# Expert layers: one gather of 8 KB double rows a slot, a ring of eight, and all weighted sums on TensorE

## The chip, the cores and the metric

The kernel runs on one core of one Trainium2 chip. The metric is device time in microseconds (us), from the start to the end of one execution. The engines are TensorE (PE; PEld is its loading of weights), VectorE (DVE), ScalarE (ACT), GpSimd (POOL) and SyncE (SP), each with its own queue of instructions, and 16 DMA engines that all queues share.

## What is computed

Two layers of a hybrid backbone run over 256 context and 512 latent tokens of width 1024. Each layer mixes tokens (attention, two kinds of scans) and then applies PEER, a layer of very many small experts. Only PEER is touched here. Each token has 8 heads, each head picks 16 of 16384 experts, and each expert is one row of a table u and one row of a table v:

```python
def block(tb):                        # tb: 128 tokens
    q = (tb @ w_q).reshape(128, 8, 2, 128)
    s = jnp.einsum('thpd,hpnd->thpn', q, keys)
    top_s, top_i = lax.top_k(s, 16)
    ...                               # 256 sums of pairs a head, top 16 of them: best_s, idx
    gate = jax.nn.softmax(best_s, -1)
    u = jnp.take(u_tab, idx, axis=0)
    act = jax.nn.gelu(jnp.einsum('td,thkd->thk', tb, u), approximate=False)
    v = jnp.take(v_tab, idx, axis=0)
    return jnp.einsum('thk,thkd->td', gate * act, v)
```

All of it is float32. The result goes through a gate, a residual and a layer norm.

## The kernel before

Both layers run as a row of stages: projections, attention, scans, the outflow stage, then `peer_stage`. Layer 0 has six tiles of 128 tokens in `peer_stage`, layer 1 has four (latent tokens only). A tile has 128 slots (8 heads by 16 experts), one expert for each of its tokens in a slot.

For slot n, POOL issues an indirect DMA (`gather_row`, L2013) that reads one row of `peer_u` for each of the 128 tokens, 4 KB each, 512 KB in all, into one of the 12 places of `ring`. DVE multiplies it with the tile's tokens `tb` and sums along the row (`dot`, L2382), which gives one number per token in `raw`. After 16 dots (BATCH) ACT applies GELU to 16 columns (L2339), and DVE multiplies them with the gates (L2400) into `wts`. 32 slots later (LAG), a second gather brings the row of `peer_v`. For three slots of four, ACT makes a diagonal matrix of the weights (`make_diag`, L2349), and PE multiplies it with the row and adds up in PSUM (L2312). One `matmul` on 512 float32 columns stands as two instructions in the trace, so a slot has four. For each fourth slot (`by_vector`, SHARE) DVE does the weighted sum itself, in `y` (L2394, the first of a tile L2391). `row_order` alternates u and v gathers; a place of the ring is reused when `dots_done`, `pe_used` or `dve_used` says that its reader is through.

Beside this, each tile's work prepares the routing of the next tile at fixed steps k of its 128: DVE normalizes its tokens (k = 6, 8), PE transposes them (L2054, k = 10), computes the queries in four groups of 32 matmuls (`route_queries`, L2070, from k = 14 each 8 steps) and the scores in four groups (L2082), ACT copies both out of PSUM (L2106, L2115), and DVE searches the top 16 in 33 steps (`route_step`, the tables in `routes`). The end of tile p - 1 (`post_first`, `post_last`: gate, residual, norm) is done in tile p at k = 35 and 37. What each engine does is thus an order written out by hand, step by step, and the engines meet in semaphores.

## Time and profile before

| | us |
|---|---|
| median of 3 runs (lowest, highest) | 6380.04 (6367.16, 6404.33) |
| the profiled execution, whole | 6375.46 |
| its span, first to last instruction | 6373.7 |
| expert stage of layer 0, first gather to last sum | 1376 to 3641 |
| expert stage of layer 1 | 4845 to 6348 |
| busy in the span: PE, DVE, POOL, ACT | 4538.3, 3922.2, 3166.6, 1126.1 |

The profile is that of one execution. In the view of windows each row is a stretch, with the busy time of each engine, the number of its instructions, the clock that TensorE was granted as a share of 2.4 GHz, the mean busy share of the 16 DMA engines and what they moved. In the view of the DMA queues, queue 0 carries POOL's transfers, queue 1 SP's and queue 10 ACT's; the share is the time of their packets against 16 engines over the stretch. A packet is one row of a transfer, or a completion.

### The profile page before, as it was taken

The page shows a single profiled execution, that of the slowest core. Times are in us where ns is not written, and L with a number is a line of the kernel's source. Part 1 is how long each engine was busy: PE and PEld are TensorE (multiplying, and loading weights), DVE is VectorE, ACT ScalarE, POOL GpSimd, SP SyncE. Part 2 cuts the span into 40 slices and gives each one's busy share as a digit, 9 for nine tenths or more (in the row PEclk, how much of TensorE's full clock was granted, in tenths as well). Part 3 has the DMA queues.
Part 4 walks back from the last instruction along what each step waited for, and adds up shares of the span by engine and source line. Part 5 has one row for each costly group of instructions (what it writes and reads, how often), then busy time and mean ns, then how long its engine had stood idle before and what let it go on. Part 6 is the DMA issues. An engine that isn't in the chain of part 4 may idle for free. (4 is left out here: it accounts for less than half of the span.)

```text
span 6373.7 us, 89454 instructions
## 1 busy us (share of the span) xinstructions
PE 4538.3 (71%) x34598; PEld 2593.9 (41%) x34598; DVE 3922.2 (62%) x7979; ACT 1126.1 (18%) x2637; POOL 3166.6 (50%) x3055
## 2 busy tenths in 40 slices
PE   6888799546676766767666687779965677676666
PEld 3445599433242422324222244459943233242222
DVE  2665434577677675867755456554458757677554
ACT  1333333001011110111110023333311101111100
POOL 0110122027777777777777501103204777777775
PEclk9998899878787988889888888879987888898888
DMA  7656421449999999999999876411146999999998
GB/s 260 233 174 221 158 62 44 174 149 353 369 345 361 367 362 356 367 367 358 352 371 368 326 261 214 141 57 51 47 158 232 358 359 352 357 360 353 370 376 321
DMA packets 570284, 1731.71 MB, mean 272 GB/s; under 512 B 106616, under 2 KB 178856, under 8 KB 565544
## 3 DMA queue, kind: packets, MB, share of 16 engines
q0 software_dynamic: 380160, 1384.97, 58.2%
q1 hardware_dynamic: 159624, 257.07, 11.7%
q10 hardware_dynamic: 30080, 83.96, 3.5%
q8 instruction: 277, 4.54, 0.3%
q14 instruction: 143, 1.17, 0.1%
HBM read 1642.85 MB, written 88.75 MB: 272 GB/s over the span
## 5 line engine op out<-in xcount | busy, mean ns | idle before, releaser
L2312 PE MATMUL pe_ps<-pe_ring,pe_diag 128*128 128x512 f32 x3840 | 2234.5, 729 | 1122.6 <-DMA pe_ring<-in_peer_v,ro_slot 1015.7
L2382 DVE SCALAR_TENSOR_TENSOR pe_ring<-pe_ring,ro_tb 128x1024 f32<-128x1024 f32 x1280 | 1563.2, 1226 | 1036.0 <-DMA pe_ring<-in_peer_u,ro_slot 969.9
L2013 POOL DMA_INDIRECT pe_ring<-in_peer_u,ro_slot x1280 | 1405.2, 1098 | 914.1 <-POOLq L2472 520.1
L2312 PEld LDWEIGHTS pe_ps<-pe_ring,pe_diag 128*128 128x128 f32 x3840 | 824.9, 231 | 2490.7 <-issue 2346.7
L2013 POOL DMA_INDIRECT pe_ring<-in_peer_v,ro_slot x1280 | 1438.1, 1123 | 520.6 <-issue 364.9
L906 PE MATMUL pp_ps<-pp_win,pp_uT 128*128 128x439 f32 (+6 forms) x1728 | 607.2, 511 | 31.0 <-issue 29.4
L2394 DVE SCALAR_TENSOR_TENSOR pe_y<-pe_ring,pe_wts,pe_y 128x1024 f32<-128x1024 f32 x310 | 398.1, 1284 | 108.3 <-DMA pe_ring<-in_peer_v,ro_slot 88.7
L906 PEld LDWEIGHTS pp_ps<-pp_win,pp_uT 128*128 128x128 f32 x1728 | 332.2, 198 | 292.0 <-issue 202.2
L1335 POOL TENSOR_TENSOR ch_m<-ch_at,ch_joins 128x256 f32<-128x256 f32 x288 | 204.0, 744 | 468.9 <-DVE ch_at L1629 468.9
L2339 ACT ACTIVATE pe_wts<-pe_raw 128x16 f32<-128x16 f32 x80 | 17.4, 218 | 2079.3 <-issue 1045.0
L2349 ACT ACTIVATE pe_diag<-c_ident,pe_wts 128x128 f32<-128x128 f32 x960 | 305.2, 390 | 337.8 <-issue 149.5
L873 POOL DMA_DIRECT2D gdcol_dram<-pp_cols_b x48 | 28.5, 600 | 575.6 <-DVE pp_x L1155 575.6
L2070 PE MATMUL pe_ps<-ro_tbT,peer_wq 128*128 128x128 f32 x2048 | 267.0, 287 | 49.4 <-issue 46.1
L2070 PEld LDWEIGHTS pe_ps<-ro_tbT,peer_wq 128*128 128x128 f32 x2048 | 254.1, 201 | 74.0 <-issue 69.9
L1326 POOL MEMSET ch_st<- 128x256 f32 x4 | 1.1, 311 | 467.1 <-POOLq L124 467.1
L1537 ACT ACTIVATE ch_xy<-ch_ps 128x512 f32<-128x512 f32 x240 | 143.7, 599 | 232.6 <-PE ch_ps L1350 232.5
L1676 DVE TENSOR_TENSOR ch_xt<-ch_xt,ch_ps 128x256 f32<-128x256 f32 x240 | 98.2, 418 | 134.4 <-PE ch_ps L1350 131.7
L1350 PE MATMUL ch_ps<-c_ident,ch_xt 64*64 64x64 f32 x3840 | 160.5, 219 | 1.6
L1350 PE MATMUL ch_ps<-c_ident,ch_nat 64*64 64x64 f32 x3456 | 129.1, 221 | 45.1 <-DMA ch_dec_in<-rwdec_dram 43.2
L1350 PE MATMUL ch_ps<-ch_xt,ch_m 64*64 64x64 f32 x3840 | 159.3, 218 | 0.6 <-issue 0.2
L1350 PE MATMUL ch_ps<-ch_xy 64*64 64x64 f32 x3840 | 142.0, 219 | 6.9 <-ACT ch_xy L1537 6.5
L1350 PEld LDWEIGHTS ch_ps<-c_ident,ch_xt 64*64 64x64 f32 x3840 | 138.1, 135 | 8.1 <-DVE ch_xt L1676 5.3
(361 smaller groups left out, 5245.3 us busy)
## 6 DMA issues: line engine op xcount, KB each, us to landing
pp_win<-in_w_in SPq DMA_DIRECT2D x24, 1756.0 KB, 11.6
at_aw<-in_w_ada SPq DMA_DIRECT2D x10, 4096.0 KB, 13.0
gd_dram<-pp_gout POOLq DMA_DIRECT2D x48, 448.0 KB, 8.8
ch_nat<-gd_dram SPq DMA_DIRECT2D x48, 448.0 KB, 4.0
pe_ring<-in_peer_u,ro_slot POOLq DMA_INDIRECT x1280
pe_ring<-in_peer_v,ro_slot POOLq DMA_INDIRECT x1280
peer_wq<-in_peer_wq ACTq DMA_DIRECT2D x2, 8192.0 KB, 33.5
rw_dram<-pp_out POOLq DMA_DIRECT2D x48, 320.0 KB, 6.1
```

Source lines behind the costliest of these rows:

```text
L873: pool.dma_start(s["gdcol"][tile * 2 + half, d].rearrange("b t m -> t b m"), cols_b[half * C:(half + 1) * C, :, 4 * d:4 * d + 4]).then_inc ...
L906: mm = pe.matmul(ps[:, RING_AT + r % 4, lo:hi], uT[:, k, i * P:(i + 1) * P], w[load % 2][:, k, lo:hi], start=(k == 0), stop=(k == KT - 1))
L1335: pool.tensor_tensor(by_pair(m[k][c % 2][:, lev]), by_pair(at[k][:]), over_pairs(joins[:, lev]), ALU.mult).then_inc(m_ready, 1)
L1350: mm = pe.matmul(out(*head), left(*head), right(*head), start=(i == 0), stop=(i == len(terms) - 1))
L1537: act.activation(xy[k][:], ps[:, B_BANK[k]], ACT.Copy).then_inc(xy_ready[k], 1)
L1676: v.tensor_tensor(xt[k][c % 2][:], xt[k][c % 2][:], ps[:, B_BANK[k], 0], ALU.subtract).then_inc(xt_ready[k], 1)
L2013: return pool.indirect_dma_start(dst, None, table, bass.IndirectOffsetOnAxis(ap=index, axis=0))
L2070: mm = pe.matmul(ps[:, banks[g % len(banks)], x * P:(x + 1) * P], r["wq"][:, k, hp * P:(hp + 1) * P], b["tbT"][:, k, :], start=(k == 0), s ...
L2312: mm = pe.matmul(ps[:, y_bank(p) + c, :], diag[:, d % DIAGS, :], ring[:, v_at[n] % RING, c * 512:(c + 1) * 512], start=(k == 0), stop=(k = ...
L2349: act.activation(diag[:, d % DIAGS, :], consts["ident"][:], ACT.Copy, scale=wts[p % 2][:, k:k + 1]).then_inc(diag_ready, 1)
L2382: v.scalar_tensor_tensor(row, row, 1.0, tb[p % 2][:], ALU.mult, ALU.mult, accum_out=raw[p % 2][:, k:k + 1]).then_inc(dots_done, 1)
L2394: v.scalar_tensor_tensor(y[:], row, w, y[:], ALU.mult, ALU.add).then_inc(dve_used, 1)
```

## The change

In the host's layout both tables become one, `peer_uv`, whose row of 8 KB holds an expert's u and v one behind the other. POOL issues one gather of 128 rows of 8 KB for a slot, in place of two. `ring` has 8 places of 8 KB a partition instead of 12 of 4 KB. LAG, BATCH, AHEAD and `row_order` are gone: each slot runs through dot (DVE), GELU of its one column, product with the gates and diagonal (all ACT), and weighted sum (PE), and only then frees its place. PE does all 128 sums of a tile. ACT waits for its own results between the three instructions of a slot. Eight diagonals are kept instead of 16.

The queries are issued one at a time (8 matmuls) at the steps QUERY_AT instead of 32 at a time; the scores, their copies, the search and the end of the former tile have other steps, and the end of the former tile is cut into six parts. The residual is loaded into `z` itself, after the store of the tile before, and `hres` is gone. The buffer `cand` of the search now lies in `sc`.

```diff
-RING = 12
-DIAGS = 16
-LAG = 32
-AHEAD = 8
-BATCH = 16
-STEPS_BEFORE = 6
-SHARE = 4
+RING = 8
+DIAGS = 8
...
-         "cand": sb("cand", [P, PH, TOPK, TOPK]), "best": sb("best", [P, PH, TOPK]), "pos": sb("pos", [P, PH, TOPK], U32),
+         "best": sb("best", [P, PH, TOPK]), "pos": sb("pos", [P, PH, TOPK], U32),
...
+    b["cand"] = b["sc"][:].rearrange("p a b -> p (a b)").rearrange("p (h k n) -> p h k n", h=PH, k=TOPK)
...
-def route_queries(pe, r, p, g):
+def route_query(pe, r, p, hp):
+
 
     b, q, ps, n, banks = r["b"], r["q"], r["ps"], p - r["first"], r["q_banks"]
-    if g == 0:
+    g, x = hp // 4, hp % 4
+    if hp == 0:
         pe.wait_ge(q["tbT_ready"], 2 * n + 2)
         if p == 0:
             pe.wait_ge(r["wq_in"], 16)
-    if 4 * n + g >= len(banks):
+    if x == 0 and 4 * n + g >= len(banks):
         pe.wait_ge(q["q_ready"], 4 * n + g - len(banks) + 1)
+    for k in range(KT):
+        mm = pe.matmul(ps[:, banks[g % len(banks)], x * P:(x + 1) * P], r["wq"][:, k, hp * P:(hp + 1) * P], b["tbT"][:, k, :], start=(k == 0), stop=(k == KT - 1))
+    if x == 3:
+        mm.then_inc(q["q_done"], 1)
...
+QUERY_AT = [19 + 8 * j // 3 for j in range(16)]
+SCORE_AT = [QUERY_AT[4 * g + 3] + 3 for g in range(4)]
+SEARCH_AT = {SCORE_AT[n // 4] + 2 + 2 * (n % 4): n for n in range(16)}
+SEARCH_AT.update({72 + 5 * n // 2: 16 + n for n in range(ROUTE_STEPS - 16)})
+EXPS_AT = 72 + 5 * 9 // 2 + 1
...
-        ring, diag = sb("ring", [P, RING, D]), sb("diag", [P, DIAGS, P])
+        ring, diag = sb("ring", [P, RING, 2 * D]), sb("diag", [P, DIAGS, P])
...
             def _(pool):
-                for at, (which, n) in enumerate(order):
-                    if which == "u" and n % SLOTS == 0 and n:
+                for n in range(N):
+                    if n % SLOTS == 0 and n:
                         pool.wait_ge(slot_ready, n // SLOTS)
-                    if at >= RING:
-                        old, m = order[at - RING]
-                        if old == "u":
-                            pool.wait_ge(dots_done, m + 1)
-                        elif by_vector(m):
-                            pool.wait_ge(dve_used, m // SHARE + 1)
-                        else:
-                            pool.wait_ge(pe_used, earlier(m) + 1)
+                    if n >= RING:
+                        old = n - RING
+                        pool.wait_ge(pe_used, old + 1)
                     k = n % SLOTS
-                    gather_row(pool, t["peer_u"] if which == "u" else t["peer_v"], ring[:, at % RING, :],
-                               slot[n // SLOTS % 3][:, k:k + 1]).then_inc(row_in[at % RING], 16)
-                pool.wait_ge(pe_used, N // SHARE * (SHARE - 1))
-                pool.wait_ge(dve_used, N // SHARE)
+                    gather_row(pool, t["peer_uv"], ring[:, n % RING, :], slot[n // SLOTS % 3][:, k:k + 1]).then_inc(row_in[n % RING], 16)
+                pool.wait_ge(pe_used, N)
...
                     if p:
-                        sp.wait_ge(z_ready, p)
-                    sp.dma_start(hres[:], s["h"][tiles[p]]).then_inc(res_in, 16)
+                        sp.wait_ge(stored, 16 * p)
+                    sp.dma_start(z[:], s["h"][tiles[p]]).then_inc(res_in, 16)
...
-                    if by_vector(n):
-                        return
-                    d = earlier(n)
-                    pe.wait_ge(diag_ready, d + 1)
-                    row_here(pe, v_at[n])
+                    pe.wait_ge(diag_ready, n + 1)
+                    row_here(pe, n)
                     for c in range(2):
-                        mm = pe.matmul(ps[:, y_bank(p) + c, :], diag[:, d % DIAGS, :], ring[:, v_at[n] % RING, c * 512:(c + 1) * 512],
-                                       start=(k == 0), stop=(k == SLOTS - 2))
+                        mm = pe.matmul(ps[:, y_bank(p) + c, :], diag[:, n % DIAGS, :], ring[:, n % RING, D + c * 512:D + (c + 1) * 512],
+                                       start=(k == 0), stop=(k == SLOTS - 1))
                     mm.then_inc(pe_used, 1)
 
-                for step in range(N + LAG):
+                for step in range(N):
                     p, k = step // SLOTS, step % SLOTS
-                    if step >= LAG:
-                        weigh(step - LAG)
+                    weigh(step)
                     if p + 1 < NT:
-                        if k == 10:
+                        if k == 16:
                             route_turn(pe, r, p + 1)
-                        if 14 <= k < 46 and k % 8 == 6:
-                            route_queries(pe, r, p + 1, (k - 14) // 8)
-                        if 19 <= k < 51 and k % 8 == 3:
-                            route_scores(pe, r, p + 1, (k - 19) // 8)
+                        if k in QUERY_AT:
+                            route_query(pe, r, p + 1, QUERY_AT.index(k))
+                        if k in SCORE_AT:
+                            route_scores(pe, r, p + 1, SCORE_AT.index(k))
...
-                def gelu(p, j):
-
-                    cols = slice(j * BATCH, (j + 1) * BATCH)
-                    act.wait_ge(dots_done, SLOTS * p + (j + 1) * BATCH)
-                    act.activation(wts[p % 2][:, cols], raw[p % 2][:, cols], ACT.Gelu).then_inc(gelu_done, 1)
-
-                def make_diag(n):
-
-                    if by_vector(n):
-                        return
-                    p, k, d = n // SLOTS, n % SLOTS, earlier(n)
-                    act.wait_ge(w_ready, n // BATCH + 1)
-                    if d >= DIAGS:
-                        act.wait_ge(pe_used, d - DIAGS + 1)
-                    act.activation(diag[:, d % DIAGS, :], consts["ident"][:], ACT.Copy, scale=wts[p % 2][:, k:k + 1]).then_inc(diag_ready, 1)
-
-                for step in range(N + LAG):
+                def weight(n):
+
+                    p, k = n // SLOTS, n % SLOTS
+                    col = slice(k, k + 1)
+                    act.wait_ge(dots_done, n + 1)
+                    act.activation(wts[p % 2][:, col], raw[p % 2][:, col], ACT.Gelu).then_inc(gelu_done, 1)
+                    act.wait_ge(gelu_done, n + 1)
+                    act.activation(wts[p % 2][:, col], wts[p % 2][:, col], ACT.Copy, scale=gates[p % 2][:, col]).then_inc(w_ready, 1)
+                    act.wait_ge(w_ready, n + 1)
+                    if n >= DIAGS:
+                        act.wait_ge(pe_used, n - DIAGS + 1)
+                    act.activation(diag[:, n % DIAGS, :], consts["ident"][:], ACT.Copy, scale=wts[p % 2][:, col]).then_inc(diag_ready, 1)
+
+                for step in range(N):
                     p, k = step // SLOTS, step % SLOTS
-                    n = step - LAG + AHEAD
-                    if 0 <= n < N:
-                        make_diag(n)
-                    if p < NT and k % BATCH == BATCH - 1:
-                        gelu(p, k // BATCH)
+                    weight(step)
+                    if p and k == 6:
+                        root(ymv, y_var, y_std, p)
...
-                    row = ring[:, u_at[n] % RING, :]
-                    row_here(v, u_at[n])
+                    row = ring[:, n % RING, 0:D]
+                    row_here(v, n)
                     v.scalar_tensor_tensor(row, row, 1.0, tb[p % 2][:], ALU.mult, ALU.mult, accum_out=raw[p % 2][:, k:k + 1]).then_inc(dots_done, 1)
 
-                def weigh(n):
-
-                    p, k, d = n // SLOTS, n % SLOTS, n // SHARE
-                    row, w = ring[:, v_at[n] % RING, :], wts[p % 2][:, k:k + 1]
-                    row_here(v, v_at[n])
-                    v.wait_ge(w_ready, n // BATCH + 1)
-                    if k == SHARE - 1:
-                        v.tensor_scalar(y[:], row, w, None, ALU.mult).then_inc(dve_used, 1)
+                def post(p, part):
+
+                    if part == 0:
+                        v.wait_ge(pe_used, SLOTS * (p + 1))
+                        v.wait_ge(gate_in, 16 * (1 + loads(p)))
+                        link(v.tensor_tensor(y[:], y_of(p), gate[:], ALU.mult))
+                    elif part == 1:
+                        v.wait_ge(res_in, 16 * (p + 1))
+                        link(v.scalar_tensor_tensor(z[:], z[:], ALPHA, y[:], ALU.mult, ALU.add))
+                    elif part == 2:
+                        ln_first(v, link, z, ystats, ymv, y_var)
+                    elif part == 3:
+                        ln_last(v, link, z[:], z[:], ymv, y_std, p + 1)
+                    elif part == 4:
+                        if p == 0:
+                            v.wait_ge(const_in, 32)
+                        link(v.tensor_tensor(z[:], z[:], g[:], ALU.mult))
...
-                routes = {24 + 2 * n: n for n in range(16)}
-                routes.update({57 + 3 * n: 16 + n for n in range(17)})
-                for step in range(N + LAG):
+                        v.tensor_tensor(z[:], z[:], bb[:], ALU.add).then_inc(z_ready, 1)
+
+                for step in range(N):
                     p, k = step // SLOTS, step % SLOTS
-                    if p < NT:
-                        dot(step)
-                    if k % BATCH == 2 and 0 < step < N + BATCH and step > BATCH:
-                        weights((step - 2) // BATCH - 1)
+                    dot(step)
+                    if p and 3 <= k < 6:
+                        post(p - 1, k - 3)
+                    if p and 7 <= k < 10:
+                        post(p - 1, k - 4)
                     if p + 1 < NT:
-                        if k == STEPS_BEFORE:
+                        if k == 11:
                             route_norm_first(v, link, r, p + 1)
-                        if k == STEPS_BEFORE + 2:
+                        if k == 13:
                             route_norm_last(v, link, r, p + 1)
-                        if k in routes:
-                            route_step(v, link, r, p + 1, routes[k])
-                    if p and k == LAG + 3 and p < NT:
-                        post_first(p - 1)
-                    if p and k == LAG + 5 and p < NT:
-                        post_last(p - 1)
-                    if step >= LAG and by_vector(step - LAG):
-                        weigh(step - LAG)
-                post_first(NT - 1)
-                post_last(NT - 1)
+                        if k in SEARCH_AT:
+                            route_step(v, link, r, p + 1, SEARCH_AT[k])
+                for part in range(6):
+                    post(NT - 1, part)
```

On PE the queries and scores of a tile's routing stand among the weighted sums. Before, in a tile of layer 0 (L2070 queries, L2082 scores, L2312 weighted sums, two matmuls a slot):

```order
L2070 MATMUL pe_ps<-ro_tbT,peer_wq 128x128 x32
L2312 MATMUL pe_ps<-pe_ring,pe_diag 128x512 x6
L2082 MATMUL pe_ps<-ro_keys,ro_qT 128x128 x4
L2312 MATMUL pe_ps<-pe_ring,pe_diag 128x512 x6
L2070 MATMUL pe_ps<-ro_tbT,peer_wq 128x128 x32
L2312 MATMUL pe_ps<-pe_ring,pe_diag 128x512 x6
L2082 MATMUL pe_ps<-ro_keys,ro_qT 128x128 x4
L2312 MATMUL pe_ps<-pe_ring,pe_diag 128x512 x6
```

After, the same place (L2066 queries, L2085 scores, L2290 weighted sums):

```order
L2290 MATMUL pe_ps<-pe_ring,pe_diag 128x512 x6
L2066 MATMUL pe_ps<-ro_tbT,peer_wq 128x128 x8
L2290 MATMUL pe_ps<-pe_ring,pe_diag 128x512 x4
L2066 MATMUL pe_ps<-ro_tbT,peer_wq 128x128 x8
L2290 MATMUL pe_ps<-pe_ring,pe_diag 128x512 x6
L2066 MATMUL pe_ps<-ro_tbT,peer_wq 128x128 x8
L2290 MATMUL pe_ps<-pe_ring,pe_diag 128x512 x6
L2066 MATMUL pe_ps<-ro_tbT,peer_wq 128x128 x8
L2290 MATMUL pe_ps<-pe_ring,pe_diag 128x512 x4
L2066 MATMUL pe_ps<-ro_tbT,peer_wq 128x128 x8
L2290 MATMUL pe_ps<-pe_ring,pe_diag 128x512 x2
```

The block of 32 query matmuls between sums is cut into four of 8, with two or three slots' sums (4 or 6 matmuls) between them, and a step now has a sum in each slot.

On ACT, before, in the same part of a tile (L2339 GELU of 16 columns, L2349 diagonals, L2106 and L2115 copies for the routing):

```order
L2349 ACTIVATE pe_diag<-c_ident,pe_wts 128x128 x3
L2115 ACTIVATE ro_sc<-pe_ps 128x512
L2349 ACTIVATE pe_diag<-c_ident,pe_wts 128x128
L2339 ACTIVATE pe_wts<-pe_raw 128x16
L2349 ACTIVATE pe_diag<-c_ident,pe_wts 128x128 x2
L2106 ACTIVATE ro_qT<-pe_ps 128x512
L2349 ACTIVATE pe_diag<-c_ident,pe_wts 128x128 x3
```

After (L2317 GELU, L2319 product with the gates, L2323 diagonal, L2118 copy of the scores):

```order
L2317 ACTIVATE pe_wts<-pe_raw 128x1
L2319 ACTIVATE pe_wts<-pe_wts,ro_gates 128x1
L2323 ACTIVATE pe_diag<-c_ident,pe_wts 128x128
L2118 ACTIVATE ro_sc<-pe_ps 128x512
L2317 ACTIVATE pe_wts<-pe_raw 128x1
L2319 ACTIVATE pe_wts<-pe_wts,ro_gates 128x1
L2323 ACTIVATE pe_diag<-c_ident,pe_wts 128x128
```

Each slot now has three instructions on ACT that hang on one another, where a slot had three quarters of a diagonal and a sixteenth of a GELU.

On POOL the alternation of `pe_ring<-in_peer_u` and `pe_ring<-in_peer_v` becomes a plain row of gathers from `in_peer_uv`, 768 in layer 0 and 512 in layer 1.

## Rows read from the trace of the kernel before

**Rows 1.** Windows: span, busy us (instructions) by engine, PEclk, DMA share, GB/s.
```profile
1376.00:3641.00 2265.00, 1524.00 (x3784) 676.84 (x3784) 1561.37 (x2934) 255.06 (x720) 1704.16 (x1536) 0.85 0.96 361
4845.00:6348.00 1503.00, 1007.99 (x2424) 440.89 (x2424) 1014.35 (x1877) 165.98 (x473) 1133.98 (x1019) 0.84 0.96 361
...
2526.00:2546.00 20.00, 15.70 (x51) 9.82 (x51) 8.54 (x15) 2.94 (x8) 8.68 (x10) 0.77 0.69 252
...
2000.00:2100.00 100.00, 63.45 (x105) 23.76 (x104) 63.17 (x91) 10.58 (x34) 78.97 (x70) 0.83 0.98 365
2100.00:2200.00 100.00, 77.71 (x319) 44.30 (x319) 66.07 (x134) 11.62 (x31) 73.64 (x70) 0.95 0.98 368
```

**Rows 2.** DMA queues, 1376 to 3641 us: packets, MB, share of 16 engines.
```profile
q0 software_dynamic: 221184, 805.40, 94.9%
```

**Rows 3.** DMA queues, 4845 to 6348 us.
```profile
q0 software_dynamic: 147415, 536.77, 95.4%
```

**Rows 4.** The chain that ended last, on the page, by engine.
```profile
POOL 13%; issue 4%; PE 3%; DMA 3%; DVE 0%; another core or an unknown queue 0%; ACT 0%; POOLq 0%; DVEq 0%
```

**Rows 5.** Line L2013, the gathers: duration ns min/median/max; POOL's idle time by releaser.
```profile
L2013 POOL DMA_INDIRECT pe_ring<-in_peer_u,ro_slot x1280: 936/942/1996, 1375.8 to 6293.2; - x183
...
  issue: 754.6, 2441
...
  PE pe_ps L2312: 109.5, 96
```

**Rows 6.** Costliest groups of the page: busy us, mean ns | idle before, releaser.
```profile
L2312 PE MATMUL pe_ps<-pe_ring,pe_diag 128*128 128x512 f32 x3840 | 2234.5, 729 | 1122.6 <-DMA pe_ring<-in_peer_v,ro_slot 1015.7
L2382 DVE SCALAR_TENSOR_TENSOR pe_ring<-pe_ring,ro_tb 128x1024 f32<-128x1024 f32 x1280 | 1563.2, 1226 | 1036.0 <-DMA pe_ring<-in_peer_u,ro_slot 969.9
L2013 POOL DMA_INDIRECT pe_ring<-in_peer_u,ro_slot x1280 | 1405.2, 1098 | 914.1 <-POOLq L2472 520.1
...
L2013 POOL DMA_INDIRECT pe_ring<-in_peer_v,ro_slot x1280 | 1438.1, 1123 | 520.6 <-issue 364.9
...
L2394 DVE SCALAR_TENSOR_TENSOR pe_y<-pe_ring,pe_wts,pe_y 128x1024 f32<-128x1024 f32 x310 | 398.1, 1284 | 108.3 <-DMA pe_ring<-in_peer_v,ro_slot 88.7
...
L2070 PE MATMUL pe_ps<-ro_tbT,peer_wq 128*128 128x128 f32 x2048 | 267.0, 287 | 49.4 <-issue 46.1
```

**Rows 7.** DMA queues, 20 to 40 us: plain loads of 4 KB rows.
```profile
q1 hardware_dynamic: 2113, 8.34, 101.7%
```

**Rows 8.** DMA queues, 1157 to 1187 us: queue 10 loads 8 KB rows of peer_wq.
```profile
q10 hardware_dynamic: 1040, 8.39, 67.4%
```

**Rows 9.** Timeline, 2516 to 2546 us: start, us, engine, [idle before].
```profile
2527.13 0.37 PE L2070 MATMUL pe_ps<-ro_tbT,peer_wq 128*128 128x128 f32 x1 [0.86 <-issue]
2529.22 0.37 PE L2070 MATMUL pe_ps<-ro_tbT,peer_wq 128*128 128x128 f32 x1 [1.72 <-issue]
...
2537.20 0.94 POOL L2013 DMA_INDIRECT pe_ring<-in_peer_v,ro_slot  x1 [8.61 <-PE pe_ps L2312]
```

**Rows 10.** Timeline of PE: one slot's sum, three in a row, six in a row.
```profile
2461.60 1.95 PE L2312 MATMUL pe_ps<-pe_ring,pe_diag 128*128 128x512 f32 x4 [2.07 <-DMA pe_ring<-in_peer_v,ro_slot]
...
2474.76 8.38 PE L2312 MATMUL pe_ps<-pe_ring,pe_diag 128*128 128x512 f32 x12 [6.13 <-DMA pe_ring<-in_peer_v,ro_slot]
...
6313.42 10.54 PE L2312 MATMUL pe_ps<-pe_ring,pe_diag 128*128 128x512 f32 x24 [0.29 <-DMA pe_ring<-in_peer_v,ro_slot]
```

**Rows 11.** Groups of DVE, layer 0's expert stage: a search step on 2048 columns.
```profile
L2172 DVE TENSOR_TENSOR ro_cand<-ro_posf,ro_iota 128x2048 f32<-128x2048 f32 x10 | 23.0, 2295 | 0.0
```

**Rows 12.** Groups of ACT, layer 0's expert stage: busy us, mean ns | idle before.
```profile
L2349 ACT ACTIVATE pe_diag<-c_ident,pe_wts 128x128 f32<-128x128 f32 x576 | 182.9, 390 | 181.8 <-issue 100.9 <-DVE pe_wts L2400 71.1 <-PE pe_ps L2312 5.6
L2339 ACT ACT_TABLE_LOAD x15 | 19.2, 1283 | 0.3
...
L2339 ACT ACTIVATE pe_wts<-pe_raw 128x16 f32<-128x16 f32 x48 | 10.4, 217 | 1235.0 <-issue 639.3 <-DVE pe_ring L2382 595.7
```

**Rows 13.** Timeline at the end of layer 1: the addition of y.
```profile
6348.56 1.23 DVE L2412 TENSOR_TENSOR pe_z<-pe_ps,pe_y 128x1024 f32<-128x1024 f32 x1 [0.38 <-PE pe_ps L2312]
```

77 lines of the change are left out of this document (17 added, 60 removed).

## The prediction

> **What bounds the kernel now.** I read the strips of busy tenths first. POOL and DMA are both high in two long stretches, the expert stage of layer 0 (1376 to 3641 us) and of layer 1 (4845 to 6348 us). Together they take 2265 + 1503 = 3768 us of the 6373.7 us span, and the diff touches the running order of nothing else. The windows view says what is scarce there: the DMA share is 0.96 in both, with PE busy 67%, DVE 69 and 67%, POOL 75% and ACT 11% [rows 1]. The DMA view says what fills it: queue 0, the gathers, holds the engines 94.9% and 95.4% of the time, 2149 + 1434 = 3583 us [rows 2, 3]. Layer 0 has 6 x 128 = 768 slots with two gathers each, so 196,608 rows of 4 KB and 16 completion packets for each of 1536 gathers, which is exactly the 221,184 packets listed. Layer 1 has 131,072 rows. One row thus costs 3583 x 16 / 327,680 = 175 ns of one DMA engine, completions included. A slot (u and v) costs 2.80 us of full DMA time and takes 3768 / 1280 = 2.94 us.
>
> The chain of waits gives POOL 13% of the span and DMA 3% [rows 4]. POOL's instruction has a median of 0.94 us but a mean of 1.10 and 1.12 us, and 754.6 / 2441 = 0.31 us lie between two [rows 5, 6]. At the median, POOL would issue a pair in 2.5 us, and the rest up to 2.94 us lies inside the instruction. It is lengthened where nothing is asked of POOL, which I read as the DMA queues pushing back. So POOL is next behind DMA, by about 15%, and the chain runs through it because it goes at DMA's pace.
>
> **The change, part by part.**
> (a) Rows of 8 KB. Bytes stay the same; starts of rows, completions and POOL instructions halve. The trace has no 8 KB gather, so I bound it by nearest rows. Plain loads of 4 KB rows: 20 us x 1.017 x 16 / (8.34 MB / 4096) = 160 ns each [rows 7]. Plain loads of 8 KB rows: 30 us x 0.674 x 16 / (8.39 MB / 8192) = 316 ns each [rows 8]. Size alone is then worth 320 to 316, about 1%. A gathered row costs 175 - 160 = 15 ns more than a plain one. If that is paid once a row, an 8 KB row costs 316 + 15 = 331 ns against 350 for two, 5.4% less, or 3583 x 0.054 = 193 us. If it is paid by the byte, it costs 346 ns, 1.1% less, or 39 us. I take 336 ns, two thirds of the way to the first: u and v of an expert are now one place in memory and half as many scattered places are visited, but the plain rows show that size does little by itself. 4.0% of 3583 us is **-143 us**. If the 15 ns went altogether (316 ns), it would be -348 us, which I hold unlikely. Were there any loss from the larger row, the plain 8 KB loads, no slower per byte beside a second queue, would have to mislead.
>
> Whole stretches show what the engines can move: the gathers run at 361 GB/s [rows 1], the plain loads of rows 7 and 8 at 8.34 MB in 20 x 1.017 us and 8.39 MB in 30 x 0.674 us, 410 and 415 GB/s [rows 7, 8]. The Trainium skill (DMA: Bandwidth & Descriptors, Where 436 GB/s comes from) puts the HBM side's limit at about 358 GB/s for a core; by it (a) would be 0 in place of -143, the far end of rival A, and the plain loads' 410 GB/s speak against it.
>
> (b) POOL. 1280 of 2560 gathers go. POOL needs 0.94 + 0.30 = 1.24 us a slot if an 8 KB row is one descriptor, 2.5 us if it were two, both below 2.7. It leaves the path. It also refills the queues fast after a dip. Between 2526 and 2546 us the DMA share was 0.69 [rows 1], since PE, with gaps of 0.9 to 1.7 us between the matmuls of a query group, held a ring slot for which POOL waited 8.6 us [rows 9]. That dip cost 20 x (0.96 - 0.69) = 5.4 us. In all POOL waited 109.5 us for PE, in 96 pieces [rows 5], most of them covered by the queue. Single queries of 8 matmuls in place of groups of 32 shorten the block. I credit **-12 us**, bounds 0 and -60 (DMA at a share of 0.975).
>
> (c) The ring. Eight slots of 8 KB at 2.7 us are 21.6 us of transfers, against 12 x 1.47 = 17.7 us. But a slot is now held from landing through DVE's dot (1.23 + 0.08 us), ACT and PE. It costs nothing while the hold is below the ring: dot 1.31, ACT 1.1 (below), PE 1.95, POOL 1.24, in all 5.6 us; with one 2.29 us search step ahead of the dot [rows 11] and a query of 8 matmuls (267 us / 128 queries = 2.1 us [rows 6]) ahead of PE, 10.0 us. Some 11 us of cover stay. A stall as in rows 9 just fits into it.
>
> (d) PE. All 128 slots of a tile instead of 96: 320 more sums, each 4 instructions. An isolated one takes 1.95 us, back to back at full clock 10.54 / 6 = 1.76 us, in a slow stretch 8.38 / 3 = 2.79 us [rows 10]. The mean is 2234.5 / 960 = 2.33 us at a granted clock of 0.85. The queries add 267 us [rows 6] and the scores and transposes some 40 more by their count, 0.24 us a slot over 1280. So 2.57 us of PE a slot against 2.7 us of DMA: 95%, nearly level. Where PE has no pause it should be granted more: the clock was 0.95 at 2100 to 2200 us, where queries kept PE 78% busy, and 0.83 at 2000 to 2100 us with 63% [rows 1]. At full clock it is 1.95 + 0.24 = 2.2 us. I take no cost, because backlogs of PE fit the cover; the bound above is the second rival.
>
> (e) DVE. 310 weighings of 1.28 us go [rows 6], with 10 openings of a sum, 80 small products and 10 additions, some 430 us off an engine that waits for DMA. They bring nothing by themselves. What stays, (1561 + 1014 - 430) / 1280 [rows 1], is 1.7 of 2.7 us a slot. Its densest part is the seven steps of 2.29 us in each tile [rows 11], one for each 2.5 slots: 2.3 + 3.3 us of dots in 6.7.
>
> (f) ACT. Three instructions a slot for 0.75 and a sixteenth: GELU of one column, product with the gate, diagonal. Nearest rows: 0.22 (for 16 columns), 0.22 and 0.39 us [rows 12], plus two waits on itself, which I put at 0.15 us each: 1.1 us of 2.7. Table loads stay three pairs a tile; a pair of 1.28 us loads, 2.6 us, now delays a slot, inside the cover.
>
> (g) Ends. The last double row of a layer still needs dot and ACT (2.4 us) before PE, and the addition of y is gone (1.23 us [rows 13]): +1.2 us for each of two layers, **+2 us**. The residual loaded into z behind the store has a tile's time. Cost nothing.
>
> Sum: -143 - 12 + 2 = -153 us from the profiled execution's 6375.5 us (span 6373.7), which lies 0.1% under the median 6380.0: **6222 us**.
>
> **Rivals.**
> A. The gathered row's extra is by the byte, or its rate is at its ceiling: -39 to 0 us, 6336 to 6375 us. For it: plain 4 KB and 8 KB rows cost the same per byte. Against it: gathers have a cost that plain loads lack, and only their count of places changes.
> B. Slower: PE becomes the bound through a low clock. With every sum at the 2.79 us of the slow stretch and routing at 0.24 us, a slot takes 3.03 us, (3.03 - 2.94) x 1280 = +115 us, **6490 us**. It decides where a sum takes 2.94 - 0.24 = 2.70 us on average. Against it: that asks for pauses, and a PE that bounds has none.
> C. The hold on a slot eats the ring: DVE, ACT and PE wait for each other at the four score steps of a tile (DVE's search waits for ACT's copy, that for PE's scores, those for earlier slots), and the queues run dry there. At 10 us for each of 8 routed tiles and 10 us for its norms it gives back 160 us: about 6380 us. Against it: the 11 us of cover.
>
> **How the numbers follow.** Forecast with the gain between the two ends of (a): 0.66. A: 0.15. B: 0.07. C: 0.12. The low end takes 331 ns and the whole of (b): 6375 - 193 - 60 = 6122, and some of a larger loss of the 15 ns: 6105. The high end reaches into A: 6345. A measurement of this kernel can tell about 0.5%, 32 us. Faster by more than that: the forecast, half of A and a quarter of C, 0.77. Within it: half of A and a third of C, 0.12. Slower: B and the rest of C, 0.11.
>
> **What would show it.** Right: queue 0 with half as many packets at 331 to 340 ns each, DMA share 0.96 or more, the stages at about 2185 and 1445 us in place of 2265 and 1503, POOL busy below 45% there, POOL waiting for PE's pe_used before most gathers. The packet time settles (a) against A; a share well below 0.96 with PE above 90% busy at a low clock shows B, and with idle PE and DVE waiting on scores, C. It is wrong if rows of 8 KB are split into two packets, or if PE or ACT take far more for a slot than 2.57 and 1.1 us.

## The result, and the profile after

The changed kernel takes 5875.1 us (median of 10 runs, 5867.2 to 5899.9), the kernel before in the same comparison 6368.2 us: ratio 0.922, 95% interval 0.920 to 0.925. That is 493 us less where 153 were forecast. The profiled execution has a span of 5868.3 us, and its two expert stages last 1963 us (1378 to 3341) and 1309 us (4535 to 5844) in place of 2265 and 1503.

The windows view of the changed kernel, one stretch inside each stage, and one that holds the whole first stage and 9 us more (span, busy us and instructions of PE, PEld, DVE, ACT, POOL, then PEclk, DMA share, GB/s):

```profile
1450.00:3300.00 1850.00, 1536.46 (x4353) 677.62 (x4354) 1261.61 (x2599) 719.73 (x2275) 820.15 (x729) 1.00 1.01 419
1378.00:3350.00 1972.00, 1619.51 (x4552) 709.96 (x4552) 1323.20 (x2696) 761.78 (x2402) 859.85 (x768) 0.99 1.00 415
4560.00:5840.00 1280.00, 1056.67 (x2912) 454.93 (x2911) 844.81 (x1703) 496.74 (x1575) 547.23 (x500) 1.00 1.01 418
```

Against [rows 1]: the DMA engines go from a share of 0.96 at 361 GB/s to 1.01 at 419, PE's clock from 0.85 to 1.00, and POOL has 729 gathers in 1850 us, one each 2.54 us. The same stretch of the kernel before, for the pace of its gathers:

```profile
1450.00:3300.00 1850.00, 1256.13 (x3140) 560.50 (x3139) 1319.76 (x2534) 212.18 (x596) 1399.71 (x1256) 0.85 0.96 360
```

There 1256 gathers make one each 1.473 us, two of them a slot of 2.95 us. This number, which the prediction did not form, turns out to be the one that matters: it is a mean over the stretch, while most gathers follow each other by 1.25 us and a minority by 1.6 us and more.

The DMA queue of the gathers in that stretch of the changed kernel (packets, MB, share of 16 engines):

```profile
q0 software_dynamic: 105191, 766.00, 99.9%
```

An 8 KB row takes 0.999 x 1850 x 16 / (766.00 MB / 8192) = 316 ns, completions included, just what the plain load of [rows 8] takes; [rows 2, 3] gave 175 ns for a gathered 4 KB row.

The page of the changed kernel: chain by engine, costliest groups (busy us, mean ns | idle before, releaser), and the gathers' issues (us to landing):

```profile
DMA 12%; PE 5%; DVE 3%; ACT 1%; issue 1%; POOL 0%; DVEq 0%; POOLq 0%
...
L2290 PE MATMUL pe_ps<-pe_ring,pe_diag 128*128 128x512 f32 x5120 | 2451.1, 612 | 649.9 <-ACT pe_diag L2323 642.8
L2352 DVE SCALAR_TENSOR_TENSOR pe_ring<-pe_ring,ro_tb 128x1024 f32<-128x1024 f32 x1280 | 1565.1, 1226 | 1020.0 <-DMA pe_ring<-in_peer_uv,ro_slot 1001.6
L2008 POOL DMA_INDIRECT pe_ring<-in_peer_uv,ro_slot x1280 | 1419.5, 1109 | 2334.9 <-PE pe_ps L2290 1772.0
...
L2317 ACT ACTIVATE pe_wts<-pe_raw 128x1 f32<-128x1 f32 x1280 | 260.4, 203 | 1768.5 <-DVE pe_ring L2352 1767.4
...
L2323 ACT ACTIVATE pe_diag<-c_ident,pe_wts 128x128 f32<-128x128 f32 x1280 | 516.2, 403 | 41.5
...
L2319 ACT ACTIVATE pe_wts<-pe_wts,ro_gates 128x1 f32<-128x1 f32 x1280 | 380.0, 297 | 41.8
...
L2066 PE MATMUL pe_ps<-ro_tbT,peer_wq 128*128 128x128 f32 x2048 | 249.3, 275 | 0.0
...
pe_ring<-in_peer_uv,ro_slot POOLq DMA_INDIRECT x1280, 15.3
```

POOL has left the chain ([rows 4] had it at 13%) and waits 1772 us for PE to free a slot; DMA is in it with 12%. POOL's instruction has the same mean as before, 1109 ns against 1098 and 1123 [rows 6], though it is asked for half as often. That speaks against queues that push back. The queries' 49.4 us of idle in [rows 6] are gone.

### The profile page after: what moved, and what is told of

Its sections match the earlier page's. It is cut to its first block and busy times, and to the rows that moved or that the text cites. A ratio compares the mean times of both kernels' runs of the same rounds, so it can differ in the third digit from the quotient of the medians.

```text
span 5868.3 us, 93474 instructions
## 1 busy us (share of the span) xinstructions
PE 4699.4 (80%) x35878; PEld 2645.9 (45%) x35878; DVE 3514.3 (60%) x7569; ACT 1969.7 (34%) x5439; POOL 1742.9 (30%) x1775
## 3 DMA queue, kind: packets, MB, share of 16 engines
q1 hardware_dynamic: 159624, 257.07, 12.8%
q14 instruction: 153, 1.25, 0.1%
## 5 line engine op out<-in xcount | busy, mean ns | idle before, releaser
L2290 PE MATMUL pe_ps<-pe_ring,pe_diag 128*128 128x512 f32 x5120 | 2451.1, 612 | 649.9 <-ACT pe_diag L2323 642.8
L2008 POOL DMA_INDIRECT pe_ring<-in_peer_uv,ro_slot x1280 | 1419.5, 1109 | 2334.9 <-PE pe_ps L2290 1772.0
L2290 PEld LDWEIGHTS pe_ps<-pe_ring,pe_diag 128*128 128x128 f32 x5120 | 894.2, 190 | 2097.4 <-ACT pe_diag L2323 1388.3
L2317 ACT ACTIVATE pe_wts<-pe_raw 128x1 f32<-128x1 f32 x1280 | 260.4, 203 | 1768.5 <-DVE pe_ring L2352 1767.4
L2323 ACT ACTIVATE pe_diag<-c_ident,pe_wts 128x128 f32<-128x128 f32 x1280 | 516.2, 403 | 41.5
L2319 ACT ACTIVATE pe_wts<-pe_wts,ro_gates 128x1 f32<-128x1 f32 x1280 | 380.0, 297 | 41.8
L2066 PEld LDWEIGHTS pe_ps<-ro_tbT,peer_wq 128*128 128x128 f32 x2048 | 248.8, 192 | 61.2 <-issue 61.2
L2066 PE MATMUL pe_ps<-ro_tbT,peer_wq 128*128 128x128 f32 x2048 | 249.3, 275 | 0.0
L981 ACT ACTIVATE pp_pout<-pp_ps 128x384 f32<-128x384 f32 (+6 forms) x108 | 53.7, 497 | 350.4 <-PE pp_ps L906 324.7
L1531 ACT ACTIVATE ch_tp<-ch_ps 128x512 f32<-128x512 f32 (+1 forms) x120 | 66.3, 554 | 229.5 <-PE ch_ps L1350 229.4
## 6 DMA issues: line engine op xcount, KB each, us to landing
pe_ring<-in_peer_uv,ro_slot POOLq DMA_INDIRECT x1280, 15.3
```

The source lines that it names most:

```text
L2008: return pool.indirect_dma_start(dst, None, table, bass.IndirectOffsetOnAxis(ap=index, axis=0))
L2066: mm = pe.matmul(ps[:, banks[g % len(banks)], x * P:(x + 1) * P], r["wq"][:, k, hp * P:(hp + 1) * P], b["tbT"][:, k, :], start=(k == 0), s ...
L2290: mm = pe.matmul(ps[:, y_bank(p) + c, :], diag[:, n % DIAGS, :], ring[:, n % RING, D + c * 512:D + (c + 1) * 512], start=(k == 0), stop=(k ...
L2317: act.activation(wts[p % 2][:, col], raw[p % 2][:, col], ACT.Gelu).then_inc(gelu_done, 1)
L2319: act.activation(wts[p % 2][:, col], wts[p % 2][:, col], ACT.Copy, scale=gates[p % 2][:, col]).then_inc(w_ready, 1)
L2323: act.activation(diag[:, n % DIAGS, :], consts["ident"][:], ACT.Copy, scale=wts[p % 2][:, col]).then_inc(diag_ready, 1)
```

## The experiments

Each kernel was timed in three rounds against the kernel before on the same chip; a ratio is to that, with its 95% interval. Pitch is 1850 us over the number of gathers in 1450 to 3300 us.

| run | gathers a slot | pitch us | DMA share | GB/s | ratio |
|---|---|---|---|---|---|
| before | 2 | 1.473 | 0.96 | 360 | 1 |
| after | 1 | 2.538 | 1.01 | 419 | 0.922 |
| e1_two_gathers | 2 | 1.487 | 0.96 | 358 | 0.998 |
| e2_before_short_dot | 2 | 1.510 | 0.93 | 351 | 1.006 |
| e3_before_in_a_row | 2 | 1.484 | 0.96 | 357 | 1.002 |
| e4_before_all_pe | 2 | 1.524 | 0.94 | 348 | 1.009 |
| e5_two_gathers_short_dot | 2 | 1.480 | 0.96 | 359 | 0.995 |
| e15_eighth_joined | 1.875 | 1.513 | 0.98 | 375 | 0.971 |
| e14_eighth_short_dot | 1.875 | 1.499 | 0.98 | 379 | 0.967 |
| e11_quarter_joined | 1.75 | 1.516 | 1.01 | 400 | 0.937 |
| e13_quarter_short_dot | 1.75 | 1.484 | 1.02 | 410 | 0.933 |
| e10_half_joined | 1.5 | 1.716 | 1.02 | 414 | 0.926 |
| e6_ring6 | 1 | 2.545 | 1.01 | 417 | 0.920 |
| e9_slow_pool | 1 | 2.541 | 1.01 | 419 | 0.916 |
| e12_slower_pool | 1 | 2.685 | 1.00 | 396 | 0.946 |
| e7_ring5 | 1 | 2.713 | 0.99 | 392 | 0.946 |
| e8_ring4 | 1 | 3.184 | 0.91 | 333 | 1.037 |
| e16_small_rows_short_dot | 2 | 1.460 | 0.32 | 95 | 0.997 |
| e17_small_rows | 2 | 1.484 | 0.31 | 93 | 1.003 |
| e18_small_rows_paced | 2 | 1.487 | 0.32 | 93 | 1.003 |

**Which part carries the gain.** The changed kernel with its rows fetched as two 4 KB rows again:

```diff
-gather_row(pool, t["peer_uv"], ring[:, n % RING, :], slot[...][:, k:k + 1]).then_inc(row_in[n % RING], 16)
+for half, table in enumerate(("peer_u", "peer_v")):
+    gather_row(pool, t[table], ring[:, n % RING, half * D:(half + 1) * D], slot[...][:, k:k + 1]).then_inc(row_in[n % RING], 16)
```

> The changed kernel with its row size undone alone: two gathers of 4 KB rows a slot, from two tables, into the two halves of the same place of the ring. Theory P (POOL's issuing bounded the kernel before: 1.11 us in the instruction and 0.31 us between two, 2.84 us a slot, and the DMA time per row was long because of it): 2560 x 1.42 = 3635 us and some waits for the two stages, 6240 to 6370 us in all. Theory S (scattered 4 KB rows stall in the DMA engines by themselves, 175 ns each): 2.80 us a slot at a share of 0.96 to 1.0, 6200 to 6370 us. Third theory, that the new order of the engines and the ring carry part of the gain: 6150 us or less.

Measured 0.998 (0.995 to 1.000): all of the gain is gone, while the order, the ring of eight and the sums on PE stay. The opposite part alone, the kernel before with `on_dve` false for all (all its sums on PE):

```diff
-    return n % SHARE == SHARE - 1
+    return False
```

> The kernel before, with all weighted sums on PE and none on DVE: one part of the change alone. P: 310 DVE instructions of 1.28 us on two operands go, a sixth of those beside the gathers, so POOL's mean falls by about 0.03 us: -77 us, about 6290 us. S: DMA is untouched, 6340 to 6400 us. If PE became a bound beside 4 KB rows: slower than 6400 us.

Measured 1.009 (1.006 to 1.012). Fetching a slot by one gather in place of two carries everything; relieving VectorE brings nothing or costs a little.

**Is it POOL's long instruction, or the scattered rows?** In the trace of before a gather takes 0.94 us beside a quiet VectorE and more where VectorE works on two tensors. So VectorE's dot (and its sums) were cut to 64 of 1024 columns, and, in another kernel, the rows were read in a row:

```diff
-v.scalar_tensor_tensor(row, row, 1.0, tb[p % 2][:], ALU.mult, ALU.mult, accum_out=...)
+v.scalar_tensor_tensor(row[:, 0:64], row[:, 0:64], 1.0, tb[p % 2][:, 0:64], ALU.mult, ALU.mult, accum_out=...)
```

> The kernel before, where DVE works on 64 of the 1024 columns in each dot and each of its weighings (the computation is left out for the other 960), and adds hres where it added y. Gathers, PE's work and the order stay. P: DVE's instructions on two operands no longer lengthen POOL's, which falls from a mean of 1.11 to 0.95 to 1.0 us, a pair to 2.5 to 2.6 us: 1280 x 2.56 = 3280 us, 5880 to 5980 us in all, and a DMA row falls to about 160 ns. S: DMA is as slow as before at 175 ns a row, 6200 to 6370 us.

> The kernel before, where every gather reads 128 rows that lie one behind another (indices 128k + p in place of the chosen experts; results are those of other experts). Number, size and order of everything else stay. S: the scatter goes, a row costs the 160 ns of plain loads, 6050 to 6150 us. P: nothing changes for POOL, 6330 to 6400 us.

Measured 1.006 (1.004 to 1.009) and 1.002 (0.999 to 1.006). POOL's instruction did fall, from 1.10 and 1.12 us to 0.97, and nothing came of it, so theory P falls. Rows in a row are no faster than scattered ones, so S falls. The same cut in e1_two_gathers:

> The changed kernel with two gathers of 4 KB rows a slot (as e1_two_gathers), and DVE's dots on 64 of 1024 columns (the other 960 left out). It differs from e2_before_short_dot in the order of PE's queries, in the ring and in its hold. Theory Q (the engines' rate depends on how much is queued, and with 4 KB rows POOL, 1.25 us a gather at best against 1.28 us of DMA, can't get ahead): POOL's mean falls to 0.96, the queue gets deeper than in e1 and rows come to about 163 ns, 0.93 to 0.96 of before. Theory G (a gathered 4 KB row costs its 175 ns whatever POOL does): 0.99 to 1.01 of before.

Measured 0.995 (0.992 to 0.997). From the views by line of this run, the gathers (mean ns | idle before):

```profile
L2008 POOL DMA_INDIRECT pe_ring<-in_peer_v,ro_slot x1280 | 1239.5, 968 | 393.0 <-issue 392.7 <-PE pe_ps L2291 0.3
L2008 POOL DMA_INDIRECT pe_ring<-in_peer_u,ro_slot x1280 | 1230.9, 962 | 1403.0 <-POOLq L2417 517.4 <-issue 337.2 <-PE pe_ps L2291 307.8
```

The instructions are 0.13 us shorter than in e1_two_gathers, and POOL's pauses have grown by nearly as much, 0.12 us: the pitch stays 1.48 us. At this point that looked like a cost of each gather on the DMA side (theory G), or a matter of how much is queued (Q).

**How deep must the queue be?** The ring of the changed kernel at 6, 4 and, later, 5 slots (`RING = 6`, and so on), and five fills on POOL ahead of each gather:

```diff
+for f in range(5):
+    pool.memset(fill[:], 0.0).then_inc(filled, 1)
+    pool.wait_ge(filled, 5 * n + f + 1)
```

> The changed kernel with six places in the ring. Q: about 4 MB stay queued in place of 6, still more than the 2.2 MB of before; the rate falls by 0 to 2%, 0.922 to 0.935 of before. G: 315 ns a row as with eight, 0.922 of before.

> The changed kernel with four places in the ring. Two places are held by the 5.6 us from landing to free, so 2 MB or less are queued. Q: rows take over 330 ns as in the kernel before, 0.99 to 1.05 of it. G: rows still take 315 ns, the DMA share drops instead, since a place needs 5.6 us of hold and 5 us or more from issue to landing: 10.6 / 4 = 2.65 us a slot, about 0.95 of before.

> The changed kernel, and POOL fills a small buffer five times ahead of each gather and waits for each, some 1.3 us, so that it needs about 2.75 us a slot, as two gathers of 4 KB did. Both theories give 1280 x (2.75 - 2.5) = +320 us on 0.922, about 0.97 of before. Q: the engines' packets get longer and their share stays above 0.96. G: packets stay at 315 ns and the share falls to 0.92.

> The changed kernel with a ring of five (six gave 0.920, four gave 1.037, with 8 KB rows of 356 ns on average). Theory D: the queue is between the two, about 1.6 MB, rows 320 to 335 ns, ratio 0.94 to 0.98. Theory G: rows 315 ns as long as POOL or the ring does not stop them altogether, time lost only as idle DMA engines; a ratio of 0.93 to 0.96 with a share below 0.97.

Ratios 0.920 (0.915 to 0.924), 1.037 (1.031 to 1.043), 0.916 (0.913 to 0.919) and 0.946 (0.939 to 0.954). POOL's spare time is worth nothing; in e9_slow_pool it waits 236 us for PE in place of 1772, and the time is the same. The 0.97 that both theories gave for this run is missed: even with the fills POOL had time left. The ring has a bend between six and five slots, at 15.3 and 12.8 us of transfers of 2.55 us each. With four slots the time is Q's (0.99 to 1.05), not G's 0.95, while e5 had been G's (0.99 to 1.01) and not Q's.

**Row size or number of gathers?** Half, a quarter and an eighth of the slots were fetched as one 8 KB row, the others as two of 4 KB:

```diff
+if n % 2 == 0:      # % 4, % 8
+    gather_row(pool, t["peer_uv"], ring[:, n % RING, :], ...)
+else:
+    two gathers, as in e1_two_gathers
```

> The changed kernel with every second slot gathered as one row of 8 KB and the others as two rows of 4 KB from separate tables (so 1920 gathers, and half of the bytes in 4 KB rows). Both theories start from the 175 ns of a gathered 4 KB row and 315 ns of an 8 KB one. Theory D (depth): a row's time is that of a plain one wherever enough gathered rows stand queued, and POOL, at 1.1 + 0.3 us for each gather and so 2.5 to 2.8 us for a pair against 2.55 us of transfers, never builds a queue. Here POOL needs 2.1 us a slot, the queue is deep, 4 KB rows take 160 to 165 ns, DMA share 1.0 at 410 to 420 GB/s, ratio 0.92 to 0.93. Theory G (each gather or each 4 KB row has its own cost): 4 KB rows stay at 173 to 176 ns, about 388 GB/s, ratio halfway between 0.92 and 1.00, 0.955 to 0.965.

> As the run before it, with only every fourth slot as one row of 8 KB: 2240 gathers, three quarters of the bytes in 4 KB rows. Theory D: POOL needs 1.75 x 1.41 = 2.47 us a slot, a little less than the 2.55 us of transfers, so the queue is somewhat deep: 4 KB rows 162 to 170 ns, ratio 0.925 to 0.955. Theory G: 4 KB rows 173 to 176 ns, ratio 0.975 to 0.985.

> The changed kernel with eight small fills of 112 ns on POOL, each waited for, ahead of each gather in place of the five tried before (which took up all but 0.2 us of POOL's time in a slot and cost nothing). A slot now costs POOL 2.75 to 2.95 us, about what a pair of gathers cost it in the kernel before, so both theories expect 6150 to 6400 us, ratio 0.96 to 1.00. They differ in what the DMA engines show. Theory D: with the queue never deep, single rows of 8 KB are held up and the mean goes from 315 to 330 to 350 ns, with a DMA share of 0.93 to 1.0 at 360 to 385 GB/s: the busy share of the kernel before was that of a shallow queue. Theory G: rows stay at 315 ns and the share falls to 0.87 to 0.92.

Measured 0.926 (0.919 to 0.932), 0.937 (0.931 to 0.944) and 0.946 (0.940 to 0.953). With half of the bytes still in 4 KB rows the whole gain is there. The gather queue of e10_half_joined:

```profile
q0 software_dynamic: 155550, 755.28, 100.6%
```

With 316 ns for each 8 KB row, (1.006 x 1850 x 16 us - 46,100 x 0.316 us) / 92,200 leaves 165 ns for a gathered 4 KB row, so 10 of its 15 ns over a plain one are gone, and theory G (173 to 176 ns) falls. e12 shows what the DMA share is worth; its 0.946 is faster than the 0.96 to 1.00 expected. Its window and its gather queue:

```profile
1450.00:3300.00 1850.00, 1479.92 (x4189) 650.48 (x4188) 1214.94 (x2519) 680.88 (x2154) 1376.97 (x6208) 0.99 1.00 396
```

```profile
q0 software_dynamic: 99225, 722.59, 98.1%
```

POOL alone sets the pace there, by construction, and waits for PE 0.3 us in all. Still the DMA engines show a share of 1.00, and an 8 KB row takes 0.981 x 1850 x 16 / (722.59 MB / 8192) = 329 ns against 316. Rows that wait for more work are booked as longer rows. A share of 0.96 to 1.00 at less than the full rate is the look of engines that are fed too slowly. The 175 ns of before look the same in the records of single packets: between 1450 and 3300 us a gathered 4 KB row took 159 ns at the median but 174 on average, since one in a hundred took over 620 ns; in e10_half_joined the mean is 163, and hardly any took over 175.

**Depth, pace of POOL, or number?** Two pairs of kernels with equal numbers of gathers, with the whole and the short dot, so at two paces of POOL's instruction:

> Every fourth slot as one row of 8 KB, the others as two of 4 KB (0.937 as such), and VectorE's dot works on 64 of its 1024 columns, so that POOL's instruction keeps its 0.97 us. The output is not the reference's. Theory D (POOL's pace against the 2.55 us of transfers sets the depth): 1.75 x (0.97 + 0.30) = 2.22 us a slot, close to the 2.1 us of the half-joined kernel: 0.92 to 0.93, queue full. Theory N (the number of gathers matters by itself, POOL's pace does not): 0.935 to 0.94, as without the short dot.

> Every eighth slot as one row of 8 KB, the others as two of 4 KB, with the short dot: 2400 gathers. The output is not the reference's. Theory D: 1.875 x 1.27 = 2.38 us a slot, still under 2.55: 0.93 to 0.95. Theory N: 0.96 to 0.975, as the eighth-joined kernel with its whole dot, a step of one eighth from the 0.995 of no joined slot.

> Every eighth slot as one row of 8 KB, the others as two of 4 KB, whole dots. Theory D: POOL needs 1.875 x 1.41 = 2.64 us a slot, a little over the 2.55 us of transfers: the queue runs low, 0.955 to 0.98. Theory N: 0.96 to 0.975.

Measured 0.933 (0.929 to 0.937), 0.967 (0.963 to 0.970) and 0.971 (0.965 to 0.976). The short dot gives 0.004 in both pairs, less than the intervals; the step from an eighth to a quarter gives 0.034. The number decides (theory N). The run that tells N from D is e14_eighth_short_dot, with 0.967 where D gave 0.93 to 0.95; e13's 0.933 lies between the two ranges, and e15's 0.971 is in both. Every run that asks for more shows a pitch of 1.46 to 1.52 us.

**Is it the bytes at all?** The two-gather kernel with rows of 1 KB, again 2560 gathers of 128 rows. The table is taken as rows of 1 KB, so an index points to other data, and the other three quarters of a row are left out:

```diff
-gather_row(pool, t[table], ring[:, n % RING, half * D:(half + 1) * D], slot[...])
+gather_row(pool, t[table].rearrange("r (a d) -> (r a) d", a=4), ring[:, n % RING, half * D:half * D + D // 4], slot[...])
```

> The changed kernel with two gathers a slot and the short dot (0.995 as such), each gather now fetching rows of 1 KB in place of 4 KB, from the same tables by the same indices: the same 2560 gathers of 128 rows with a quarter of the bytes. The output is not the reference's. Theory N (something allows one gather of 128 rows only every 1.48 to 1.51 us, whatever VectorE does): the pitch of the gathers stays at 1.48 to 1.50 us, ratio 0.98 to 1.00, with the DMA engines at less than half. Theory T (the transfers of 4 KB rows hold POOL back when the queue is shallow): with the transfers gone POOL issues every 1.27 us, 2.54 us a slot, ratio 0.92 to 0.935 unless PE's 2.3 to 2.5 us a slot bound first.

> The same with whole dots: two gathers a slot of 128 rows of 1 KB. The output is not the reference's. Theory N: pitch 1.48 to 1.50 us, ratio 0.98 to 1.00. Theory T: POOL's own pace with its instruction lengthened by VectorE, 1.1 + 0.3 = 1.41 us a gather, 2.82 us a slot, ratio 0.97 to 0.98.

Measured 0.997 (0.994 to 1.000) and 1.003 (1.001 to 1.006). The windows of the two:

```profile
1450.00:3300.00 1850.00, 1432.71 (x4001) 663.99 (x4001) 507.08 (x2408) 614.53 (x1989) 1233.57 (x1267) 0.91 0.32 95
```

```profile
1450.00:3300.00 1850.00, 1421.65 (x3970) 653.90 (x3968) 1116.88 (x2380) 615.84 (x1959) 1361.74 (x1247) 0.92 0.31 93
```

A quarter of the bytes, the DMA engines busy a third of the time, and 1267 and 1247 gathers in the stretch, where the kernel before had 1256. The transfers did not set its time. The gather queue of e16_small_rows_short_dot:

```profile
q0 software_dynamic: 60772, 166.02, 30.6%
```

These are 48 packets a gather, completions included (a packet of 4 KB holds four rows here), where the kernel before has 144, so the number of recorded packets does not set the pace either. The last run spaced these gathers by a small fill each:

```diff
+pool.memset(fill[:], 0.0).then_inc(filled, 1)
+pool.wait_ge(filled, RING + 2 * n + half + 1)
```

> The run of 1 KB rows with the short dot (0.997 as such: POOL's gathers mostly 1.25 us apart, but 1.46 us on average, with pauses on POOL, ACT and VectorE for which the trace shows no releaser), with one small fill of 112 ns on POOL, waited for, ahead of each gather, so that no gather can follow the last by less than 1.40 us. The output is not the reference's. Theory C (gathers that follow each other without a pause hold up the other engines' signals, and the pauses come from that): with the little room the pauses go, the pitch is 1.40 us, 2.80 us a slot, ratio 0.96 to 0.975, and the trace shows few waits without a releaser. Theory K (a gather of 128 rows has a fixed pace of its own near 1.48 us): pitch 1.48 to 1.50 us, ratio 0.995 to 1.005. If the fill merely adds to POOL's time and the pauses stay: pitch 1.60 us, ratio 1.04 to 1.06.

Measured 1.003 (1.000 to 1.006). The usual distance of two gathers rose from 1.25 to 1.35 us (medians between 1450 and 3300 us), the mean went from 1.46 to 1.49. The fill took its time out of the pauses, as the long instruction had done. Theory C falls: the pauses do not come from gathers that follow each other without a gap. What is left is a mean pace of the gathers, near 1.48 us for 128 rows (theory K). It is no fixed time of a single gather: in e16, 1106 of 1266 distances are under 1.3 us, 113 are over 2.4 us, and the last packet of a gather ended 1.5 us after POOL's instruction at the median. So nothing stood queued in the DMA engines, and the mean comes from the pauses. Every gather here has 128 rows and 16 completions, so these runs do not tell whether its number, its rows or its completions count.

**One rule, fitted to the pitches.** A slot takes the larger of 2.55 us (its 1 MB at 419 GB/s, with the ring and POOL not in the way) and 1.49 us times its gathers. For 1.875 gathers this gives 2.79 us, (2.79 - 2.94) x 1280 = -192 us or 0.970, measured 0.971 and 0.967; for 1.75, 2.61 us, -422 us or 0.934, measured 0.937 and 0.933; for 1.5 and 1, 2.55 us, -499 us or 0.922, measured 0.926 and 0.922.

**How the limit looks from the other engines.** Waits of ACT between 1450 and 3300 us in e1_two_gathers (engine, tile, line, releaser: us, times, longest):

```profile
ACT pe_wts L2318 <- DVE pe_ring L2353: 554.5, 292, 10.8
ACT pe_wts L2318 <- issue: 376.3, 231, 4.4
ACT ro_sc L2118 <- remote: 80.3, 9, 12.7
```

and of the changed kernel:

```profile
ACT pe_wts L2317 <- DVE pe_ring L2352: 986.1, 651, 4.0
ACT ro_sc L2118 <- PE pe_ps L2085: 48.8, 20, 4.2
ACT ro_qT L2109 <- PE pe_ps L2066: 43.5, 20, 3.2
```

Waits without a visible releaser ("issue", "remote") are there on ACT, VectorE and POOL wherever the gathers ran at their limit, and nearly absent at one gather a slot. Part of them may only lack their record: of PE's 768 updates in layer 0 of the count that frees a slot, 562 are recorded in e1_two_gathers, and all in the changed kernel. The recorded ones, one for each sum of 2 us, came between 1450 and 3300 us less than 0.12 us behind the one before in 31 of 338 cases in the kernel before, in 53 of 475 in e1_two_gathers, 80 of 501 in e16 and 58 of 487 in e18, but in none of 728 in the changed kernel, 678 in e10 and 684 in e12. In e1_two_gathers POOL paused some 70 times in layer 0 ahead of a slot's first gather, half of them until over 7 us after the sum that freed the slot had ended; in the changed kernel it was 0.27 us after in 655 of 667 cases. Signals arrive late and in bursts when gathers are at their limit. Whether that is the limit's cause or another effect of it is open, and so is whether the recording of the events, of which many are missing just there, has a part in it.

## Why the prediction was wrong

Faster was the right direction, but not by the mechanism that was priced: the gain came from the number of gathers, and the prediction took it from the cost of a row in the DMA engines.

- **What bounds the kernel now.** This step failed, and the sum with it. I took the DMA share of 0.96 for a bound and POOL's 13% of the chain [rows 4] for the pace of DMA. It was the other way round: the gathers, by their number, set 2 x 1.473 = 2.95 us a slot, and the DMA share was that of engines fed too slowly. What spoke for it in the rows that I had: plain loads at 410 and 415 GB/s beside gathers at 361 [rows 1, 7, 8], and POOL without a break, 2843 us of instructions, 755 between them and some 110 of waits in 3768 us [rows 5, 6].
- **(a) The rows.** -143 us with 336 ns a row; it measured 316 ns, the case "if the 15 ns went altogether", -348 us, that I held unlikely. The 15 ns were for the most part no property of a gathered row (165 ns in e10), so this case is met in number alone; the row was not what had to be priced. Since 0.96 also became 1.01, the share that (b) had held nearly fixed added the rest: (2.95 - 2.55) x 1280 is some -500 us.
- **(b) POOL.** That it leaves the path is right (POOL 44% busy, waiting for PE at 1175 of 1280 gathers), the price was not: -12 us, bounds 0 and -60. "The DMA queues pushing back" was wrong: POOL's instruction falls to 0.97 us with VectorE's short dots (e2, e5) and stays at 1.09 us with whole dots at a quarter of the bytes (e17), so it is lengthened by VectorE, and that costs nothing. The means also give 2 x (1.11 + 0.31) = 2.84 us a pair, so not all of the 2.94 us lay inside the instruction, as it was read. The place held "next behind DMA by about 15%" was first.
- **(c) The ring.** No cost is right. The hold was well worked out: from the dot's start to the end of the sum 4.27 us in the trace, 1.31 + 1.1 + 1.95 = 4.36 expected. The cover was not 11 us: six slots, 15.3 us, are enough, five cost 0.026, so eight leave about 5 us, an estimate.
- **(d) PE.** 1536 / 729 = 2.11 us a slot, not 2.57, since the clock rose from 0.85 to 1.00. It was busy 83% of the stretch, and idle 650 us before its sums in the whole execution, where it had been 1123.
- **(e), (f), (g).** VectorE is at 1261.6 / 729 = 1.73 us a slot, 1.7 expected; ACT's three instructions 0.90 us, 0.83 expected without the waits; the product with the gate takes 297 ns where I took 220. The ends don't show.
- **The rivals.** A falls: the extra of the gathered row was neither by the byte nor at a ceiling. Its sentence on the page went by about 358 GB/s as HBM's limit (the Trainium skill, DMA: Bandwidth & Descriptors, Where 436 GB/s comes from); the trace does not agree, with 419 GB/s over 1850 us of gathers. B falls with the clock of 1.00, C with ACT's and VectorE's waits above. The rival that was missing is the one that the runs bear out: that gathers have a mean pace, whatever their bytes.
- **The signs** named ahead: half the packets, POOL under 45%, POOL waiting for PE and a share over 0.96 came; 331 to 340 ns and stages of 2185 and 1445 us did not, by 316 ns and 1963 and 1309 us.

## What to carry to other kernels

A DMA share near 1 proves a bound only if the rate is the one that plain loads reach beside it; below that rate, look for what feeds the queue too slowly, and count operations per time in each stretch. Gathers on this queue came on average no faster than one of 128 rows each 1.46 to 1.52 us, with 1 KB as with 4 KB rows, so put as many bytes into a row as can be used, until the transfers (here 2.55 us for 1 MB) take longer than that. By an estimate from 1.49 us and 419 GB/s the two meet at some 620 KB a gather, rows of about 4.9 KB; no run lies between 4 and 8 KB. One experiment that takes bytes away and keeps the number, at the start, would have saved half of the others.
